# The last two weight jobs of an MLP, and the final norm behind them, taken by halves of the tokens

**Profile.** One profiled execution on the slowest core, in us unless ns is written; L12 is line 12 of the kernel. 1 busy time (PEld: TensorE's weight loads), 2 busy tenths in 40 slices (PEclk: granted clock), 3 DMA queues, 4 the chain that ended last, 5 costly groups with the idle time before them and its releaser, 6 DMA issues.

```text
span 1191.6 us, 17496 instructions
## 1 busy us (share of the span) xinstructions
PE 1177.9 (99%) x6284; PEld 1014.3 (85%) x6284; DVE 898.7 (75%) x1080; ACT 644.1 (54%) x830; POOL 167.6 (14%) x169
## 2 busy tenths in 40 slices
PE   9999999999999999999999999999999999999996
PEld 7888899999988989888888888888888888888885
DVE  6658766786667967768887878878788878687764
ACT  6445545555555756655644565645465554476453
POOL 2907500030322503300000000000000000000043
PEclk9999999999999999999999999999999999999998
DMA  9664543344544444537446545646735645645631
GB/s 359 256 249 177 209 177 141 142 158 158 215 174 177 169 181 145 179 139 247 156 164 246 205 150 212 212 141 212 251 120 199 249 160 188 247 157 186 237 127 71
DMA packets 79122, 224.72 MB, mean 189 GB/s; under 512 B 3793, under 2 KB 4177, under 8 KB 68561
## 3 DMA queue, kind: packets, MB, share of 16 engines
q1 hardware_dynamic: 78336, 220.22, 51.8%
q10 hardware_dynamic: 720, 3.59, 0.8%
HBM read 221.69 MB, written 2.10 MB: 188 GB/s over the span
## 4 chain that ended last, share of the span: by engine, by line
PE 96%; DVE 1%; ACT 1%; issue 1%; DMA 1%; POOL 0%; SPq 0%; DVEq 0%; ACTq 0%
PE extra L1661 14%; PE extra L1663 14%; PE extra L1662 14%; PE banks L1414 5%; PE banks L1416 5%; PE banks L1415 5%; PE banks L1412 5%; PE banks L1409 5%; PE banks L1410 5%; PE banks L1455 3%; PE banks L1457 3%; PE banks L1456 3%; PE banks L1681 2%; PE banks L1682 2%; PE banks L1683 2%; PE extra L1683 2%
## 5 line engine op out<-in xcount | busy, mean ns | idle before, releaser
L740 ACT ACTIVATE w_high<-staged 128x1024 fp32r<-128x1024 f32 x282 | 295.3, 1058 | 250.8 <-PE extra L1663 213.4
L1198 DVE TENSOR_TENSOR w_low<-staged,w_high 128x1024 fp32r<-128x1024 f32 x282 | 342.0, 1226 | 105.0 <-ACT w_high L740 103.4
L904 DVE TENSOR_TENSOR w_low<-staged,w_high 128x1024 fp32r<-128x1024 f32 x151 | 196.7, 1307 | 91.3 <-ACT w_high L478 87.3
L478 ACT ACTIVATE w_high<-staged 128x1024 fp32r<-128x1024 f32 x144 | 151.3, 1057 | 125.7 <-PE banks L1457 47.5
L1661 PE MATMUL extra<-w_high,part_a 128*128 128x512 f32 x400 | 156.8, 392 | 0.0
L1663 PE MATMUL extra<-w_high,part_a 128*128 128x512 f32 x400 | 155.8, 389 | 0.0
L1662 PE MATMUL extra<-w_low,part_a 128*128 128x512 f32 x400 | 155.7, 389 | 0.0
L1661 PE MATMUL extra<-w_high,part_b 128*128 128x512 f32 x336 | 132.0, 393 | 0.0
L1663 PE MATMUL extra<-w_high,part_b 128*128 128x512 f32 x336 | 130.9, 390 | 0.0
L1662 PE MATMUL extra<-w_low,part_b 128*128 128x512 f32 x336 | 130.8, 389 | 0.0
L1414 PE MATMUL banks<-part_a,w_high 128*128 128x256 f32 x384 | 110.1, 287 | 0.1
(11 more groups left out here) (254 smaller groups left out, 2286.3 us busy)
## 6 DMA issues: line engine op xcount, KB each, us to landing
staged<-in_wup SPq DMA_DIRECT2D x64, 1024.0 KB, 5.1
staged<-in_wdown SPq DMA_DIRECT2D x64, 1024.0 KB, 5.1
staged<-in_wqk SPq DMA_DIRECT2D x32, 1024.0 KB, 4.8
staged<-in_wv SPq DMA_DIRECT2D x12, 1024.0 KB, 5.0
staged<-in_wbc SPq DMA_DIRECT2D x8, 1024.0 KB, 5.3
staged<-in_wmk SPq DMA_DIRECT2D x4, 1024.0 KB, 4.7
staged<-in_woa SPq DMA_DIRECT2D x4, 1024.0 KB, 4.7
staged<-in_wcq SPq DMA_DIRECT2D x4, 1024.0 KB, 4.8
```

Of the source, the lines that this page charges most:

```text
L478: nc.scalar.activation(w_high[:, job % 2, cols], staged[:, job % 4, cols], ACT.Copy).then_inc(high_ready, 1)
L740: nc.scalar.activation(half_4d(w_high, h), src, ACT.Copy).then_inc(high_ready, made)
L904: tt(w_low[:, job % 2, cols], staged[:, job % 4, cols], f32(w_high[:, job % 2, cols]), ALU.subtract).then_inc(low_ready, 1)
L1198: tt(half_4d(w_low, h), src, f32(half_4d(w_high, h)), ALU.subtract).then_inc(low_ready, made)
```

**Timings so far.**

| | before |
|---|---|
| time, median of three runs | 1193.88 us |
| time of the profiled execution | 1193.42 us |
| its span in the profile | 1191.6 us |
| granted TensorE clock, mean | 0.997 |
| TensorE (PE) busy | 1177.9 us, 99% |
| VectorE (DVE) busy | 898.7 us, 75% |
| ScalarE (ACT) busy | 644.1 us, 54% |
| GpSimd (POOL) busy | 167.6 us, 14% |
| share of PE in the chain that ended last | 96% |

**Task.**

```python
def rms_norm(x, g):
    x32 = x.astype(jnp.float32)
    y = x32 * lax.rsqrt(jnp.mean(x32 * x32, axis=-1, keepdims=True) + RMS_EPS)
    return (y * g.astype(jnp.float32)).astype(x.dtype)

def reference(x, mem, ...):
    ...
    for l in range(DEPTH):
        ...
        u = jnp.einsum('bsd,df->bsf', rms_norm(x, g_mlp[l]), w_up[l])
        x = x + jnp.einsum('bsf,fd->bsd', jnp.square(jax.nn.relu(u)), w_down[l])
    return rms_norm(x, g_final)
```

**Patch.** The last two jobs (tiles 14 and 15) are multiplied for the tokens 0 to 127 of both tiles, and then for the tokens 128 to 255: four half jobs, each of which goes over all 16 blocks of its tile's weights. A w_high matmul has 256 columns then and a w_low matmul 128. The transposes of y for tiles 6, 7, 14 and 15 move into the job of tile 13. The norm sum, the factor, the scaling and the stores are done by halves of the tokens; that of the first half stands on TensorE between the third and the fourth half job. The stores write three pieces of the first half (4, 6 and 6 tiles) and five of the second (1, 2, 5, 4 and 4 tiles), with rows of 512 bytes in memory.

```diff
-OUT_PIECES = (1, 1, 2, 4, 4, 4)
+OUT_PIECES = ((4, 6, 6), (1, 2, 5, 4, 4))
...
@@ sync engine: stores @@
-            for n, tiles in enumerate(out_tiles):
-                sp.wait_ge(y_ready, n + 1)
-                sp.dma_start(out[:, tiles, :], x_gained[:, tiles, :]).then_inc(stored, 16)
-            sp.wait_ge(stored, 16 * len(out_tiles))
+            for t in range(QT):
+                tokens = slice(t * P, (t + 1) * P)
+                for n, tiles in enumerate(out_tiles[t]):
+                    sp.wait_ge(y_ready, t * len(out_tiles[0]) + n + 1)
+                    sp.dma_start(out[:, tiles, tokens], x_gained[:, tiles, tokens]).then_inc(stored, 16)
+            sp.wait_ge(stored, 16 * (len(out_tiles[0]) + len(out_tiles[1])))
...
@@ GpSimd @@
-            for n in range(LAST_JOBS):
+            for n in range(LAST_JOBS - 3):
                 add_upper(n // 4, n % 4)
-                if n < LAST_JOBS - 1:
-                    add_lower(n // 4, n % 4)
+                add_lower(n // 4, n % 4)
+            add_upper(1, 1)
+            add_upper(1, 2, 1)
+            add_upper(1, 3, 2)
+            add_lower(1, 1, 2)
...
@@ ScalarE @@
-            for n in range(LAST_JOBS):
+            for n in range(LAST_JOBS - 3):
                 last_job(n // 4, n % 4, n >= 4)
-            norm_factor(N_LAST, D, extra[3], F_LAST)
+            last_split(1, 3, 0)
+            for s in range(1, 4):
+                upper = 4 + s
+                act.wait_ge(y_added, 8 + (2 * s + 1))
+                gained(upper)
+                act.wait_ge(acc_made, 8 + (SUMMED[N_LAST] + 2 * s) - (s - 1))
+                nc.scalar.activation(squares[:, 1, :], x[:, upper, :], ACT.Square).then_inc(upper_square, 1)
+                if s == 1:
+                    last_split(1, 3, 1)
+            act.wait_ge(taken, OUT_LAST + LAST_JOBS - 2)
+            gained(KT - 3)
+            for t in range(QT):
+                tokens = slice(t * P, (t + 1) * P)
+                for m in range(2):
+                    tile = KT - 2 + m
+                    act.wait_ge(last_halves, 2 * t + m + 1)
+                    if t == 0 and m == 0:
+                        act.wait_ge(acc_made, SUMMED[N_LAST + 1])
+                    nc.scalar.activation(squares[:, m, tokens], x[:, tile, tokens], ACT.Square).then_inc(last_square, 1)
+                    nc.scalar.activation(x_gained[:, tile, tokens], x[:, tile, tokens], ACT.Copy,
+                                         scale=gains[:, G_FINAL + tile:G_FINAL + tile + 1]).then_inc(x_gain, 1)
+                act.wait_ge(sum_ready, N_LAST + 1 + t)
+                nc.scalar.activation(factor[:, F_LAST, tokens], extra[t][:, tokens], ACT.Ln, bias=eps[:, :],
+                                     scale=1.0 / D).then_inc(log_ready, 1)
+                act.wait_ge(log_ready, N_LAST + 1 + t)
+                nc.scalar.activation(factor[:, F_LAST, tokens], factor[:, F_LAST, tokens], ACT.Exp,
+                                     scale=-0.5).then_inc(factor_ready, 1)
...
@@ VectorE @@
-            for n in range(LAST_JOBS):
+            for n in range(LAST_JOBS - 3):
                 last_job(n // 4, n % 4, n >= 4)
-
+            last_split(1, 3, 0)
+            for s in range(1, 4):
+                dve.wait_ge(y_turned, 4 + (s + 1))
+                for side in range(2):
+                    tile = x[:, LAST_JOBS * side + 4 + s, :]
+                    tt(tile, tile, extra[s][:, side * T:(side + 1) * T], ALU.add).then_inc(y_added, 1)
+            last_split(1, 3, 1)
...
+            def last_tile(t, m):
+
+                tile = x[:, KT - 2 + m, t * P:(t + 1) * P]
+                src = bank[2 * (1 - t) + m]
+                dve.wait_ge(half_done, last_half(1) + 5 + 2 * t + m)
+                tt(tile, tile, src[:, 0:P], ALU.add).then_inc(last_added, 1)
+                dve.wait_ge(last_added, 2 * t + m + 1)
+                tt(tile, tile, src[:, P:2 * P], ALU.add).then_inc(last_halves, 1)
+
+            def scaled(t, tiles):
+                tokens = slice(t * P, (t + 1) * P)
+                tt(x_gained[:, tiles, tokens], x_gained[:, tiles, tokens],
+                   factor[:, F_LAST:F_LAST + 1, tokens].to_broadcast([P, tiles.stop - tiles.start, P]),
+                   ALU.mult).then_inc(y_ready, 1)
+
+            last_tile(0, 0)
+            last_tile(0, 1)
+            last_tile(1, 0)
             dve.wait_ge(factor_ready, N_LAST + 1)
             dve.wait_ge(x_gain, KT)
-            for tiles in out_tiles:
-                tt(x_gained[:, tiles, :], x_gained[:, tiles, :],
-                   factor[:, F_LAST:F_LAST + 1, 0:T].to_broadcast([P, tiles.stop - tiles.start, T]),
-                   ALU.mult).then_inc(y_ready, 1)
+            scaled(0, out_tiles[0][0])
+            scaled(0, out_tiles[0][1])
+            last_tile(1, 1)
+            scaled(0, out_tiles[0][2])
+            dve.wait_ge(factor_ready, N_LAST + 2)
+            dve.wait_ge(x_gain, KT + 2)
+            for tiles in out_tiles[1]:
+                scaled(1, tiles)
...
@@ TensorE @@
-            for n in range(LAST_JOBS):
+            for n in range(LAST_JOBS - 2):
                 i, s = n // 4, n % 4
...
-            pe.wait_ge(y_added, 2 * LAST_JOBS)
-
-            pe.wait_ge(acc_made, SUMMED[N_LAST + 1])
-            mm(extra[3][:, 0:T], ones, acc[:, :], start=True, stop=False)
-            pe.wait_ge(last_square, 1)
-            mm(extra[3][:, 0:T], ones, squares[:, 1, :], start=False, stop=True).then_inc(sum_ready, 1)
+                        for m in (n, n + 1, n + 2) if n == LAST_JOBS - 3 else (n,):
+                            if m > n:
+                                pe.wait_ge(y_added, 2 * (m - 3))
+                            for tile in (m, LAST_JOBS + m):
+                                for t in range(QT):
+                                    at = tile // LAST_JOBS * T + t * P
+                                    last = nc.tensor.transpose(extra[m % 4][:, at:at + P],
+                                                               y[:, t, tile * P:(tile + 1) * P], ident)
+                            last.then_inc(y_turned, 1)
+
+
+            def half_tokens(t, m, half):
+
+                out, tokens = bank[2 * (1 - t) + m], slice(t * P, (t + 1) * P)
+                h = 4 + 2 * m + half
+                pe.wait_ge(low_ready, last_half(1) + (h + 1))
+                slot = half_slot(h)[0]
+                for n in range(8):
+                    kt = 8 * half + n
+                    cols = slice(half * HALF + n * P, half * HALF + (n + 1) * P)
+                    high, low = w_high[:, slot, cols], w_low[:, slot, cols]
+                    both, both_out = part_b[:, kt, :, tokens], out[:, 0:2 * P].rearrange("p (a n) -> p a n", a=2)
+                    if kt % 2 == 0:
+                        mm(both_out, high, both, start=kt == 0, stop=False)
+                    last = mm(out[:, 0:P], low, part_b[:, kt, 0, tokens], start=False, stop=False)
+                    if kt % 2:
+                        last = mm(both_out, high, both, start=False, stop=kt == KT - 1)
+                return last
+
+            def last_sum(t):
+
+                tokens = slice(t * P, (t + 1) * P)
+                pe.wait_ge(y_added, 2 * LAST_JOBS)
+                pe.wait_ge(acc_made, SUMMED[N_LAST + 1])
+                mm(extra[t][:, tokens], ones, acc[:, tokens], start=True, stop=False)
+                for m in range(2):
+                    pe.wait_ge(last_square, 2 * t + m + 1)
+                    last = mm(extra[t][:, tokens], ones, squares[:, m, tokens], start=False, stop=m == 1)
+                last.then_inc(sum_ready, 1)
+
+            for m in range(2):
+                pe.wait_ge(taken, OUT_LAST + 3 + m)
+                half_tokens(0, m, 0)
+                half_tokens(0, m, 1).then_inc(half_done, 1)
+            pe.wait_ge(taken, OUT_LAST + 5)
+            half_tokens(1, 0, 0)
+            half_tokens(1, 0, 1).then_inc(half_done, 1)
+            last_sum(0)
+            pe.wait_ge(taken, OUT_LAST + 6)
+            half_tokens(1, 1, 0)
+            half_tokens(1, 1, 1).then_inc(half_done, 1)
+            last_sum(1)
```

More of the change, by code:

```diff
@@ L199, in build @@
         acc_clear, sq_made, acc_made = sem("acc_clear"), sem("sq_made"), sem("acc_made")
-        last_square = sem("last_square")
+        last_square, last_halves, last_added = sem("last_square"), sem("last_halves"), sem("last_added")
         sum_ready, log_ready, factor_ready = sem("sum_ready"), sem("log_ready"), sem("factor_ready")
@@ L290, in build @@
         SLOT_S, SLOT_RA, SLOT_RB, SLOT_RC = (0, 2), (2, 0), (2, 0), (0, 2)
-        out_tiles = [slice(sum(OUT_PIECES[:n]), sum(OUT_PIECES[:n + 1])) for n in range(len(OUT_PIECES))]
+        out_tiles = [[slice(sum(pieces[:n]), sum(pieces[:n + 1])) for n in range(len(pieces))]
+                     for pieces in OUT_PIECES]
         @block.sync
@@ L367, in _ @@
```

(34 more changed lines are left out.)

**Effect.** Change in run time: +0.16%.

The changed kernel takes 1195.53 us (median of 22 runs, 1194.73 to 1196.62); the kernel before, run beside it, 1193.66 us (22 runs, 1193.21 to 1194.34). The ratio is 1.0016 with a 95% interval of 1.0010 to 1.0021: 1.9 us more, between 1.2 and 2.5. The span of the profiled execution grew by 1.5 us, from 1191.6 to 1193.1.

What follows compares the result with a forecast made beforehand. The prediction took TensorE to bound the kernel where the change acts. TensorE's 4.0 us more, less 3.2 us gained at the end, made 0.8 us more: 1194.7 us, between 1191.6 and 1199.0.

Steps and rivals of the forecast that it cites:

- the likeliest case: For the whole kernel's time: within 0.2%, given a chance of 0.50, against faster 0.20 and slower 0.30.
- TensorE was to need 4.0 us more: On TensorE: 3.3 us for the w_low matmuls of the half jobs and some 0.65 for the first half's norm sum.
- the end was to give back 3.2: After the last matmul: 8.0 us in place of 11.2, a gain of 3.2 us.
- a floor of 0.11 us: In the half jobs: 64 w_low matmuls take 0.11 us each, where halving would give 0.058, costing 3.3 us.
- The forecast's two other ways: For the 128-column w_low matmuls: twice the floor, 1201.4 us, or hidden loads and halved times, 1191.4 us.
- matmuls of 128 columns at twice the floor: In the half jobs, the strongest way to slower: 0.21 us each, another 6.7 us, 1201.4 us; slower had 0.30.
- matmuls that hide their loads and halve: In the half jobs: the matmuls hide their weight loads and halve, giving 1191.4 us; faster had 0.20.
- the first half's norm sum, put between the last two half jobs: On TensorE, between the last two half jobs: it adds some 0.65 us.
- the part after the last matmul shrinks from 11.2 to 8.0 us: At the kernel's end: chain 2.2, second half's scaling 2.8 and last stretch 3.0 us, together 8.0 in place of 11.2.
- The chain from the last matmul to the first scaling: Two adds, square, sum, Ln and Exp after the last matmul: 3.09 us falls to 2.2 with half the columns.
- scaling: On VectorE after the chain: only the second half is left, some 2.8 us in place of 4.77.
- the stretch from the end of scaling to the end of the span: At the very end, mostly a store's landing: 3.35 us falls to some 3.0, the last store being 256 KB, not 512.

**Why the prediction was right, and where its terms were off.**

The forecast was 1194.7 us in a range of 1191.6 to 1199.0, with a move of under 0.2% as the likeliest case. Measured were 1195.53 us, 0.16% more (0.10% to 0.21%): a small loss, in the range and within the likeliest case, though the interval reaches past its bound. The range also holds a small gain, so that the time lies in it says little; the terms say more. TensorE was to need 4.0 us more and needed 4.30; the end was to give back 3.2 and gave back 2.80. Both misses fall to the same side and make the loss larger than the 0.8 us of the forecast.

**The main cause.** Taking the last two jobs by halves of the tokens makes TensorE load each block of weights twice, and a half job is bound by these loads. A pair of blocks (two w_high and two w_low matmuls) needs four loads of 128x128 weights and takes 0.46 us, or 0.115 us a load, where half of the 0.70 us before would be 0.35. Over the 32 pairs of the four half jobs this comes to 3.66 us as measured (unrounded, a pair costs 0.114 us more). With these half jobs alone, and one norm sum and factor for all tokens and scaling and stores of whole rows behind them, TensorE's part was 3.66 us longer and the kernel took 1196.94 us, 3.28 more than before. The overlapped end of the whole change gives back 2.80 us, and the first half's norm sum takes 0.67: 3.66 + 0.67 - 2.80 is the 1.5 us of the span (0.03 is left over). Some 0.4 us more of the 1.9 lies outside the profiled span, in every kernel with the end by halves; the forecast had no term for it, and its cause stays open.

**That matmuls with new weights have a floor of 0.11 us was right.** The forecast read it from four matmul records of a single column (0.50 us) and four transposes (0.44 us) in the kernel before. The 0.50 us was read loosely, as it runs to the end of the last one, but the starts bear the floor out: the last three are 0.11 us apart (513.19, 513.30 and 513.41 us). It came out at 0.115, and the term at 3.66 us in place of 3.3. That the load sets it was not shown then, and two runs showed it. With half the moving columns of the w_low matmuls left out, a pair still took 0.46 us and the kernel 1195.25 us; with half the weight columns of w_low left out, and as many matmuls of as many columns, a pair took 0.41 us and the kernel 1193.70 us. The forecast's two other ways fall by the traced pace of the changed kernel itself, 0.46 us a pair: matmuls of 128 columns at twice the floor (0.21 us each, 1201.4 us in all) would make it some 0.65 us, and matmuls that hide their loads and halve (1191.4 us) 0.35.

The Trainium skill, in "TensorE: Matmul & The Clock Gate", section "LDWEIGHTS (loading the stationary operand)", says that a load takes time by its number of columns, columns / 1.2 in ns. For 128 columns that is 107 ns as an estimate; the trace has 115, and agrees that the columns set it.

**That the first half's norm sum, put between the last two half jobs, adds some 0.65 us to TensorE was right:** 0.67 us in the trace.

**That the part after the last matmul shrinks from 11.2 to 8.0 us was right in kind and 0.4 us too much.** Measured were 8.41 us. The chain from the last matmul to the first scaling was given 2.2 us and took 2.29; scaling was given 2.8 and took 2.56. The term that failed is the last: I let the stretch from the end of scaling to the end of the span shrink from 3.35 to 3.0 us because the last store is half as large, and it grew to 3.56. Stores by halves of the tokens go in rows of 512 bytes, which the DMA engines moved at 286 GB/s with no idle time left, while VectorE scaled the second half at some 410 GB/s (an estimate, 1 MB in 2.56 us). The same kernel with output and x_gained laid out for rows of 0.5 to 3 KB moved 383 GB/s, needed 2.78 us for that stretch, and took 1194.59 us. I had read the size of a store, and not the length of its rows. The Trainium skill, in "DMA: Bandwidth & Descriptors", section "Specifications", gives 512 bytes as the least transfer that reaches line rate. In these stores rows of that length moved 286 GB/s and longer ones 383, so the trace differs from it, and the measurement decides.

**As built here, the gain came from the overlap, not from the halving.** With the last two jobs over all tokens again and only the end by halves, the kernel took 1194.90 us, 1.2 more than before: the first factor came 0.7 us sooner after the last matmul, but all scaling and all stores of short rows then stood behind it, and the stretch after scaling grew from 3.35 to 5.03 us. Whether halving alone would gain with long rows is not shown.

**What to carry to other kernels.**

Before cutting the moving side of a matmul in two to let the end of a kernel start sooner, count the weight loads that it adds: once the columns of a matmul take less time than the load of the next block, further cutting doubles the matmuls and saves nothing on each (here a matmul of 256 columns and a load of 128x128 weights both take some 0.115 us). Rows with tiny matmuls and transposes in the profile of the kernel at hand showed that floor before any run. And when a store is cut along an inner axis, look at how long its contiguous rows become, not only at its bytes: the part that it lets start sooner can be lost again to a slower transfer.

**What the runs showed of the hardware that was not expected.**

- A step of this matmul stream takes the longer of two things, as far as these runs go: the columns of the matmul that runs, and the load of the block for the next one. With each w_low load halved from 128 to 64 weight columns, a pair of blocks fell from 0.46 to 0.41 us: about 0.055 us was saved on the load that ran under a 128-column matmul, and nothing on the one under a matmul of 256 columns (0.12 us by its columns alone, half of the 0.23 us that 512 took). So the saving was 1.8 us where I expected 3.6. The rule was read from these rows after the run and not tested by another.
- With the DMA engines full, stores in rows of 512 bytes moved 286 GB/s; the same bytes moved at 383 GB/s in rows of 2 to 2.5 KB, and at 401 GB/s in the rows of 4 KB of the kernel before.
- Every kernel with the end by halves and its eight stores was timed 2.09 to 2.28 us above its profiled span, those with six stores of whole rows 1.73 to 1.86. Which of the differences between them causes it was not tested.
